# A hybrid encoder layer: a later bonus product, Pool's sums released by single uses, weights split ahead of parameters, new orders around the mixing

## What was changed

In the projection the bonus product moves from f = 3 to f = 4, and VectorE's multiplication by v (`bv`) and its store to the next part's first slot. Pool's three sums wait each for the last use of its own input instead of all for `bv` and its store. The first two weight splits stand ahead of the wait for the parameters. In the mixing the work for tile 0 stands ahead of the rounds, woven with the split of the output weights, the first product waits for the pieces of that split one by one, and the preparation of tile 1 stands between the halves of the first product. The scatters of tile 6 move to the expert stage, and there VectorE first works out which expert comes first, so that its weights are asked for before the table is made.

```diff
 # mix_out_and_route
+        first_a = (["yroot.0"] + parts("whigh", 0, 3) + on(0, "aff0 aff1 aff2 aff3") + parts("whigh", 3, 6) + ["high.0"]
+                   + parts("whigh", 6, ND))
+        first_v = (on(0, "ysum ymean ymeand ycent ysq yvar yinv ynorm") + parts("wrest", 0, 4) + on(0, "bon gated")
+                   + parts("wrest", 4, 6) + ["rest.0"] + parts("wrest", 6, ND))
...
-            for t in tiles[:-1]:
+            for t in tiles[:-2]:
                 pool.wait_ge(dves, V(f"cast.{t}"))
...
 # mix_out_and_route, ScalarE
             act.wait_ge(early_once, 64)
+            y_root(0)
+            split_w(range(3))
+            affine(0)
+            split_w(range(3, 6))
+            high(0)
+            split_w(range(6, ND))
...
 # mix_out_and_route, VectorE
+            center(0)
+            norm_y(0)
+            split_w(range(4))
+            gate_y(0)
+            split_w(range(4, 6))
+            rest(0)
+            split_w(range(6, ND))
...
 # mix_out_and_route, TensorE
                 for n in range(ND):
+                    if not t and not h:
+                        pe.wait_ge(dves, V(f"wrest{n}.0"))
...
             pe.wait_ge(early_once, 64)
+            turn_y(0)
             for r in rounds:
...
                     mix(r, 0)
+                if r == 0:
+                    turn_y(1)
                 if on_tile(r - 1):
                     turn(r - 1)
...
-                if on_tile(r + 2):
+                if r >= 0 and on_tile(r + 2):
                     turn_y(r + 2)
 # expert_rows
-            sp.wait_ge(table_made, 1)
-            e = entry(sp, EXPERT, 0, 0, EXPERTS - 1)
+            sp.wait_ge(table_step, TS("first_i"))
+            e = sp.value_load(e_first[0:1, 0:1], min_val=0, max_val=EXPERTS - 1)
             for c in range(SLOTS):
                 load(c, e)
+            sp.wait_ge(table_made, 1)
...
-            for q in range(TOP_K):
-                pool.indirect_dma_start(row_token, bass.IndirectOffsetOnAxis(ap=there[:, NT - 1, q:q + 1], axis=0),
-                                        token[:, NT - 1:NT], None).then_inc(scattered, 16)
+            for t in (NT - 2, NT - 1):
+                for q in range(TOP_K):
+                    pool.indirect_dma_start(row_token, bass.IndirectOffsetOnAxis(ap=there[:, t, q:q + 1], axis=0),
+                                            token[:, t:t + 1], None).then_inc(scattered, 16)
...
                 line("cnt", nc.vector.tensor_copy(cnt[:], hc[5][:, 0:EXPERTS]))
+                line("much", nc.vector.scalar_tensor_tensor(out=much[:], in0=cnt[:], scalar=float(P), in1=left[:],
+                                                            op0=ALU.is_gt, op1=ALU.mult))
+                line("most", nc.vector.tensor_reduce(most[:, 0:1], much[:], AX.X, ALU.max))
+                line("count_up", ts(most[:, 1:2], most[:, 0:1], -1.0, float(EXPERTS), ALU.mult, ALU.add))
+                line("first_f", nc.vector.scalar_tensor_tensor(out=most[:, 0:1], in0=most[:, 0:1], scalar=0.0,
+                                                               in1=most[:, 1:2], op0=ALU.is_gt, op1=ALU.mult))
+                line("first_i", nc.vector.tensor_copy(e_first[:], most[:, 0:1]))
 # project_and_prepare
+        behind = lambda q: (q - FIRST) // LONG - 1 if q > FIRST and (q - FIRST) % LONG == 0 else None
...
+                if behind(q) is not None:
+                    store_bonus(behind(q))
                 if f == 4:
                     store(c)
...
-                if c:
-                    pool.wait_ge(dves, V(f"bv.{c - 1}"))
-                    pool.wait_ge(kept, c * 32)
-                for x, i in (("k", K_), ("r", R_), ("v", V_)):
+                for x, i, used in (("k", K_, "kd1"), ("r", R_, "r1"), ("v", V_, "bv")):
+                    if c:
+                        pool.wait_ge(dves, V(f"{used}.{c - 1}"))
+                    if c and i == V_:
+                        pool.wait_ge(kept, c * 16)
                     pool.wait_ge(acts, A(f"out.{cols.index(c + i * RW_TILES)}"))
                     line(f"s{x}.{c}", tt(rkv[i][:], zr[i][:, 0:T], zr[i][:, 2:T + 2], ALU.add))
...
-                    dve.wait_ge(pes, M(f"bonus.{c}"))
-                    if c:
-                        dve.wait_ge(kept, c * 32)
-                    line(f"bv.{c}", mul(bon[:], psY[:], v[:]))
+            def weigh_v(c):
+                dve.wait_ge(pes, M(f"bonus.{c}"))
+                if c:
+                    dve.wait_ge(bonus_kept, c * 16)
+                line(f"bv.{c}", mul(bon[:], psY[:], v[:]))
+
+            split(0)
+            split(1)
             dve.wait_ge(par_loaded, 16 * 8)
...
-            split(0)
-            split(1)
             dve.wait_ge(edge, 1)
             for q in slots:
                 if 1 <= q <= 3:
                     shift_low(q - 1)
+                if behind(q) is not None:
+                    weigh_v(behind(q))
...
                     if not d and c:
-                        act.wait_ge(dves, V(f"bv.{c - 1}"))
+                        act.wait_ge(dves, V(f"inc1.{c - 1}"))
...
                     act.wait_ge(pes, M(f"a{d}.{c}"))
+                    if c:
+                        act.wait_ge(dves, V(f"b{d}.{c - 1}"))
...
-                elif f == 3:
+                elif f == 4:
                     pe.wait_ge(dves, V(f"q1.{c}"))
                     both(psY, k.head_ones[:], ksum)
```

More of the change, by code:

```diff
@@ L1022, in mix_out_and_route @@
         on = lambda t, text: [f"{n}.{t}" for n in text.split()] if 0 <= t < NT else []
[L1023 to L1028, removed]
-            on(r - 1, "h") + on(r + 2, "ysum ymean ymeand ycent ysq yvar") + on(r - 1, "inv m")
-            + on(r - 2, "logit max idx idf neg hot0 hot1 hot2 hot3 mask count inve gate") + on(r + 1, "bon gated")
-            + on(r + 2, "yinv ynorm") + (parts("wrest") if r == -2 else [])
-            + on(r - 3, "rank turned only to place prod dest cast") + on(r + 1, "rest") for r in rounds], [])))
@@ L1033, in mix_out_and_route @@
-        M = Steps(" ".join(sum([
-            on(r, "mix0") + on(r - 1, "turn") + on(r, "mix1") + on(r - 2, "rank") + on(r - 1, "logit") + on(r + 2, "ygate yturn")
-            for r in rounds], [])))
+        rounds = range(-1, NT + 3)
+        parts = lambda name, a, b: [f"{name}{n}.0" for n in range(a, b)]
+        first_a = (["yroot.0"] + parts("whigh", 0, 3) + on(0, "aff0 aff1 aff2 aff3") + parts("whigh", 3, 6) + ["high.0"]
+                   + parts("whigh", 6, ND))
+        first_v = (on(0, "ysum ymean ymeand ycent ysq yvar yinv ynorm") + parts("wrest", 0, 4) + on(0, "bon gated")
+                   + parts("wrest", 4, 6) + ["rest.0"] + parts("wrest", 6, ND))
@@ new lines, in mix_out_and_route @@
+        A = Steps(" ".join(first_a + sum([
+            on(r - 1, "sq root") + on(r + 2, "yroot") + on(r + 1 if r >= 0 else NT, "aff0 aff1 aff2 aff3")
+            + on(r - 2, "exp") + on(r + 1 if r >= 0 else NT, "high") + on(r - 1, "mTa mTb") for r in rounds], [])))
+        V = Steps(" ".join(["expertf", "basef"] + first_v + sum([
+            on(r - 1, "h") + on(r + 2, "ysum ymean ymeand ycent ysq yvar") + on(r - 1, "inv m")
+            + on(r - 2, "logit max idx idf neg hot0 hot1 hot2 hot3 mask count inve gate")
+            + on(r + 1 if r >= 0 else NT, "bon gated") + on(r + 2, "yinv ynorm")
+            + on(r - 3, "rank turned only to place prod dest cast") + on(r + 1 if r >= 0 else NT, "rest") for r in rounds], [])))
@@ L1036, in mix_out_and_route @@
+        M = Steps(" ".join(on(0, "ygate yturn") + sum([
+            on(r, "mix0") + (on(1, "ygate yturn") if r == 0 else []) + on(r - 1, "turn") + on(r, "mix1") + on(r - 2, "rank") + on(r - 1, "logit")
+            + (on(r + 2, "ygate yturn") if r != -1 else []) for r in rounds], [])))
         block = ctx.enter_context(nc.Block())
@@ L1109, in y_root, with split_w @@
                                                         bias=k.eps[:, 2:3], scale=1.0 / HEAD))
-            def split_w():
+            def split_w(which):
                 act.wait_ge(wo_loaded, 16)
-                for n in range(ND):
+                for n in which:
                     line(f"whigh{n}.0", nc.scalar.copy(wo_high[:, n, :], wo[0][:, n, :]))
@@ L1154, in _ @@
                     y_root(r + 2)
-                if r == -2:
-                    split_w()
-                if on_tile(r + 1):
+                if 0 <= r < NT - 1:
                     affine(r + 1)
@@ L1400, in expert_rows @@
         some = sb("psome", [P, 1])
+        left, much = sb("pleft", [P, EXPERTS]), sb("pmuch", [P, EXPERTS])
+        most, e_first = sb("pmost", [P, 2]), sb("pe_first", [P, 1], I32)
         vals = sb("pvals", [P, 6])
@@ L1434, in expert_rows @@
         V = Steps("glu0 lin0 mul0 act0 glu1 lin1 mul1 act1")
-        TS = Steps("limit expert lane cnt over extra some none first_one tailed n_tailed n_extra others swap swapped pos "
```

(22 more changed lines are left out.)

## The program it belongs to

```python
z = u @ w_in                                      # one projection, 27 column tiles of 128
# RWKV half: centred shift of z, low-rank decay w and rate a, k_dir, b_dir per direction
kk = k * k_k;  kk = kk * rsqrt(sum(kk*kk, head) + 1e-12)
bonus = sum(r * mean(k_dir) * r_k, head) * v      # added to the scan's result
o = concat((group_norm(y) + bonus) * g, attention) # g = sigmoid(gd) @ g2
h = h + o @ w_out;  m = rmsnorm(h) * g_ffn
vals, idx = top_k(m @ w_router + b_router, 4)     # 32 experts
h = h + sum over the 4 of gate * expert(m)
```

## The kernel as it stood

| | |
|---|---|
| time, median of 3 | 3476.63 us (3471.65 to 3477.21) |
| the profiled execution | 3477.96 us, span 3476.5 us |
| TensorE busy, mean granted clock | 3059.7 us (88%), 0.933 |
| VectorE, ScalarE, Pool busy | 1894.6, 1325.4, 447.4 us |
| first weight copy of the projection ends; first split starts; first product starts | 74.1; 78.6; 79.88 us |
| last instruction of Pool in the attention; first load of the mixing | 1485.3; 1489.3 us |
| last scatter issued by Pool in the mixing; first instruction of Pool in the expert stage | 1662.0; 1671.7 us |
| first expert's weights asked for; its first rows turned on TensorE | 1684.1; 1699.3 us |

### Profiler output for the unedited kernel

How to read it: one execution, slowest core, us unless ns; L and a number is a source line. 1 busy time by engine, 2 the same in 40 slices (tenths; PEclk the granted TensorE clock), 3 DMA queues, 4 the chain that set the end, 5 groups by cost and what they waited for, 6 DMA issues and landing times. The chain is left out here.

```text
span 3476.5 us, 63458 instructions
## 1 busy us (share of the span) xinstructions
PE 3059.7 (88%) x23034; PEld 2144.7 (62%) x23035; DVE 1894.6 (54%) x2693; ACT 1325.4 (38%) x1853; POOL 447.4 (13%) x606
## 2 busy tenths in 40 slices
PE   5988879999999678869399999999999999999968
PEld 3866657888888556557155545445455666666646
DVE  4355534444444367767354646446465566666655
ACT  3333323434434267635133333233334444444421
POOL 1022221111111220002200001100010000000021
PEclk8988889999999879979699999999999999999989
DMA  4122233333333410044476767567667998999973
GB/s 153 55 105 105 105 118 103 107 97 98 121 107 98 153 55 25 13 159 107 159 269 224 265 229 249 192 225 259 235 245 282 338 338 324 328 335 338 339 278 139
DMA packets 388520, 649.57 MB, mean 187 GB/s; under 512 B 44140, under 2 KB 140088, under 8 KB 387384
## 3 DMA queue, kind: packets, MB, share of 16 engines
q1 hardware_dynamic: 341480, 531.80, 43.5%
q10 hardware_dynamic: 21536, 65.02, 5.3%
q0 software_dynamic: 25424, 51.70, 4.6%
HBM read 539.05 MB, written 109.33 MB: 187 GB/s over the span
## 5 line engine op out<-in xcount | busy, mean ns | idle before, releaser
L1639 DVE TENSOR_TENSOR wrest<-wslot,whigh 128x2048 fp32r<-128x2048 f32 x264 | 586.9, 2285 | 10.7 <-ACT whigh L1556 10.0
L1556 ACT CAST whigh<-wslot 128x2048 fp32r<-128x2048 f32 x264 | 483.7, 1900 | 1.4 <-issue 1.4
L1850 PE MATMUL hc<-wslot,aTt 128*128 128x512 f32 x1024 | 455.9, 598 | 0.0
L1850 PEld LDWEIGHTS hc<-wslot,aTt 128*128 128x128 f32 x1024 | 186.8, 190 | 233.1 <-issue 212.6
L1798 PE MATMUL hc<-whigh,xparts 128*128 128x512 f32 x544 | 223.7, 411 | 0.0
L1799 PE MATMUL hc<-wrest,xparts 128*128 128x512 f32 x544 | 216.8, 399 | 0.0
L1800 PE MATMUL hc<-whigh,xparts 128*128 128x512 f32 x544 | 216.3, 398 | 0.0
L270 ACT COPY N<-pb 128x256 f32<-128x256 f32 x288 | 107.3, 373 | 278.3 <-PE pb L401 258.5
L1560 ACT ACTIVATE sig<-glu 128x512 f32<-128x512 f32 (+1 forms) x80 | 50.6, 632 | 408.7 <-DVE glu L1651 339.7
L2635 PE MATMUL zp<-u_high,winh 128*128 128x512 f32 x432 | 180.5, 418 | 18.5 <-DVE winr L2457 18.5
L1806 PE MATMUL hc<-whigh,xparts 128*128 128x512 f32 x480 | 196.3, 409 | 0.0
(11 more groups left out here) (405 smaller groups left out, 5951.3 us busy)
## 6 DMA issues: line engine op xcount, KB each, us to landing
wslot<-in_w SPq DMA_DIRECT2D x192, 2048.0 KB
expert_out<-zeros ACTq DMA_DIRECT2D x15, 2048.0 KB, 7.7
scan_ops<-res SPq DMA_DIRECT2D x8, 2048.0 KB, 10.1
opt<-scan_ops SPq DMA_DIRECT2D x64, 256.0 KB, 3.2
expert_out<-yo ACTq DMA_DIRECT2D x64, 256.0 KB, 7.3
win<-in_w_in SPq DMA_DIRECT2D x27, 512.0 KB, 4.0
byhead<-scan_ops SPq DMA_DIRECT2D x128, 64.0 KB, 2.7
wslot<-in_w_ple_gate SPq DMA_DIRECT2D x4, 2048.0 KB
```

The costliest lines, as they stand in the source:

```text
L1556: nc.scalar.copy(part_of(w_high[c], h), part_of(w[c], h)).then_inc(high_made, 1)
L1639: nc.vector.tensor_tensor(part_of(w_rest[c], h), part_of(w[c], h), part_of(w_high[c], h), ALU.subtract).then_inc(rest_made, 1)
L1850: return nc.tensor.matmul(hc[c][:], aT[:, q, :], w[c][:, q, :], start=False, stop=(q == ND - 1))
```

## Expected

TensorE was taken to bound all three places. Projection 61 us, mixing's front 10, its end 8 and first expert 5 sum to 84, less 9 for new waits: 75 us less, 3402 us, 8 in 10 between 3380 and 3432.

## Measured

Run time went down by 2.6%.

The changed kernel took 3387.19 us (median of 4, 3383.24 to 3390.74) against 3476.92 us: a ratio of 0.9741, 95% interval 0.972 to 0.9761, so 90 us less. The profiled execution has a span of 3381.7 us (before 3476.5), TensorE busy 3032.6 us (before 3059.7) at a mean granted clock of 0.946 (before 0.933). TensorE does the same 23034 products in 27 us less of busy time. The profiled execution of the changed kernel is the fastest of its four (3383.24 us), so that the profiles lie 94.8 us apart and the medians 90.

What follows compares the result with a forecast made beforehand.

Steps and rivals of the forecast that it cites:

- The main mechanism: Projection: TensorE's waits for key squares and bonus sum go, with clock and start gains, less 5 us: 61 us.
- the ends of the mixing: Mixing's front and passage to the experts: first product 10 us sooner, `pones` wait 8 less, first expert's rows 5.
- Main cause: Projection: three stalls for key squares (37.4 us, Pool's late sum) and four for the bonus sum (15.3) go: 52 us.
- TensorE's clock: Projection: TensorE runs at half clock behind a stall (0.51); without the stalls 10 us come back.
- The start: Start of the projection: splitting the weights ahead of the parameters gives about 4 us.
- The end of the projection: After the projection's last product: the last part's 4 MB of stores end closer behind it; 5 us taken off.
- The front of the mixing: Mixing's start: the 16.8 us wait for tile 0's gated values shrinks; first product near 1510, not 1520: 10 us.
- The passage to the experts: Mixing's end: four scatters fewer cut the 15.8 us `pones` wait by about 8; earlier first expert's weights give 5.
- The strongest way to the other side: Projection: Pool's sums beside VectorE's busiest slots slow it, adding 91 us to its chain; time near 3490 us.
- new waits: Taken off the whole sum of 84 us, no place named: 9 us for waits that the change might add.

## Looking back

### Why the prediction was right, and which of its terms were not

The forecast was 75 us less, 3402 us; measured were 90 us less, 3387.19 us, inside the range of 3380 to 3432 and near its fast end. The main mechanism was right: the projection brought most of the gain, for the reason given. With the projection's part of the change alone the kernel took 3398.56 us against 3477.13, 78.6 of the 90 us. That the sum came this near is in part luck: the projection was forecast 21 us too small and the ends of the mixing 8 us too large.

**Main cause.** In the projection TensorE stood still 52.7 us, three times about 12.5 us for the squares of the next part's keys and four times 3.8 us for the bonus sum. Both waits are gone. The three long ones came from one semaphore wait of Pool: its sum of k waited for the last part's bonus store and started at 237.7 us, although the sum has nothing to do with that store and the last use of the buffer it writes was over before 205. The kernel before, at the first of the three places (instructions; then the bonus stores of all four parts and their time to landing):

```profile
212.78 1.22 DVE L2450 TENSOR_TENSOR bon<-psY,rkv 128x1024 f32<-128x1024 f32 x1
...
221.02 0.58 SPq L2375 DMA_DIRECT2D scan_vals<-rkv  x1
...
225.75 1.10 SPq L2382 DMA_DIRECT2D bonus<-bon  x1
...
237.66 6.16 POOL L2424 TENSOR_TENSOR rkv<-zr 128x1024 f32<-128x1024 f32 x3 [32.44 <-issue]
```

```profile
L2382 SPq DMA_DIRECT2D bonus<-bon x4: 1097/1186/1257, 225.8 to 493.2; - x4
...
DMA to landing us min/median/max: 9.8/11.8/12.4
```

The product was ready at 214.0 us. SyncE, which takes its steps in order, came to this part's stores at 221.0 and issued the bonus store last, at 225.8; that store of 0.5 MB then landed after 11.8 us, behind 4 MB of scan operands, where the first store of the part, as large, took 5.4. So of the 23.7 us between product and sum about half is the place of the store in SyncE's program and half its landing.

With Pool's wait alone loosened, so that each sum waits for the last use of its own buffer, the kernel took 3430.63 us, 46.5 less; with the sums of k and r kept behind the bonus product and let past the stores only, 3427.1 us, 50.0 less. So the stores were the cause, as the prediction said, and the finer waits on the uses of k and r weren't needed while the bonus product came early. What is left to the 78.6 us is the later bonus product (the 27 slots took 369.9 us with Pool's wait loosened alone and 345.5 with the whole projection changed, 24.4 less for 15.2 us of waits) and the start.

**TensorE's clock: mis-sized.** Counted were 10 us for products that no longer run at half clock behind a stall; measured were 19.4 us, the difference of TensorE's busy time over the same products, 364.38 and 345.00 us. The clock was 0.51, the 1.2 GHz level, in the window behind one long stall, and 0.99 over all slots once there were no stalls. The 10 us stand for the long stalls; the four short ones cost as well: releasing Pool gave back 10 us of clock, the later bonus product another 9 (24.4 - 15.2). The bonus product itself, four passes, took 3.78 us straight behind such a stall, in the kernel before, and 1.88 us in the changed kernel:

```profile
205.24 3.78 PE L2641 MATMUL psY<-low,head_ones 128*128 128x512 f32 x4 [3.83 <-DVE low L2528]
```

```profile
202.42 1.88 PE L2686 MATMUL psY<-low,head_ones 128*128 128x512 f32 x4
```

**The start: mis-sized by a misread row.** The prediction had 4 us, from a weight copy that ended at 74.1 us to the split at 78.6. That copy was the third; the first ran from 69.09 to 70.13 us, so that the split could begin 8.5 us sooner. The row of 74.1 us in the table of the kernel before, named as the first copy's end, is the third's as well. From the first weight load to the first product the kernel before took 14.9 us, the changed one 6.6: 8.3 us. A stretch of the timeline that begins at 72 us shows the third copy as if it were the first; the first start of all 27 copies tells which it is.

**The end of the projection: wrong.** 5 us were taken off because the last part's 4 MB of stores would end behind the last product. From the last product to the scan's first load it took 12.2 us, before 13.8, and the same 12.2 in every kernel with the changed projection. Nothing was given back.

**The front of the mixing: right in place, given back later.** The first product came 9.7 us sooner (21.0 instead of 30.7 us after the first load; forecast 10), but from the first to the last product it then took 123.3 instead of 117.4 us, so that 3.8 of the 9.7 were left. Other kernels put the rest lower: from the first load to the last product it took 144.3 us here and 146.1 us in three more kernels with this front, against 147.8 to 148.5 in four with the old one, so about 2 us. The step that failed is that the first product's start would carry on. Tile 1 (the second of eight) was not ready. ScalarE, VectorE and TensorE in that stretch, changed kernel:

```profile
1433.11 0.69 DVE L1201 TENSOR_REDUCE yst<-yb 128x8 f32<-128x512 f32 x1
1436.24 0.69 DVE L1179 TENSOR_TENSOR ocat<-ocat,bvt 128x512 f32<-128x512 f32 x1 [2.45 <-ACT ocat L1125]
...
1438.88 1.23 DVE L1179 TENSOR_TENSOR orest<-ocat,ohigh 128x1024 fp32r<-128x1024 f32 x1 [0.27 <-ACT ohigh L1139]
1440.14 1.22 DVE L1179 TENSOR_TENSOR ht<-hp,xin 128x1024 f32<-128x1024 f32 x1
```

```profile
1433.89 0.30 ACT L1112 ACTIVATE yst<-yst,eps 128x8 f32<-128x8 f32 x1 [4.95 <-DVE yst L1201]
1434.22 1.93 ACT L1125 ACTIVATE ocat<-ytp,lngains 128x128 f32<-128x128 f32 x4
```

```profile
1437.71 1.16 PE L1350 MATMUL ggp<-gins,g2s 128*128 128x128 f32 x8 [0.62 <-DVE ocat L1179]
1438.70 0.62 PE L1355 MATMUL ytp<-ident,yf 128*128 128x128 f32 x4
1441.51 0.47 PE L1314 MATMUL hp<-wo_high,ohigh 128*128 128x512 f32 x1 [2.19 <-DVE ht L1179]
```

Tile 1's affine step on ScalarE (1434.22) stands in order behind the root of tile 2, which waits for tile 2's variance on VectorE (1433.11). Tile 1's rest is ready at 1440.1, and `h` of tile 0 stands behind it on VectorE, so TensorE has only the small products of the fence above between about 1437 and 1441.5 us. Before, tile 1 was prepared while TensorE waited for tile 0. From the first to the last product TensorE was busy 120.84 of 123.70 us in the changed kernel and 117.55 of 117.80 before: of the 5.9 us given back 2.6 are idle time. The other 3.3 are busy time: some of it in the first 6 us, at a granted clock of 0.62 where it was 0.92 before, some in tile 1's small products, which stood ahead of the first product before. Another order that closes the gap wasn't tried.

**The passage to the experts: moved, not won.** Forecast were 8 us from the earlier end of the mixing and 5 from the first rows. TensorE's wait for `pones`, a constant that Pool makes among the first instructions of the expert stage, did lose 9.1 us (15.8 to 6.7), and the weights were asked for 18.1 us sooner, relative to the mixing's last product; but Pool's first fetch came 29.8 us behind `pones` instead of 12.6. The term put at nothing, and the step that failed, is what the four scatters that left one block cost in the next. Four scatters issued there landed in a median of 3.7 us in the kernel before (4.5 and 6.7 us with the weights late and early), eight in 9.8 (weights late) or 14.3 us (weights early), and two copies of 2 KB queued behind them held up the fetch. All together this passage gave 1.9 us of the 13. With tile 6's scatters put back the kernel took 3385.68 us against 3387.19, no difference that the timing shows (85.9 and 86.0 us from the last product of the mixing to the second of the experts); with the weights asked for late, as before, and the scatters moved, 3388.20 us; with both undone, 3390.74 us and 90.8 us. In times these four can't be told apart. In the profiles the early weights show a gain where only four scatters stand in the expert stage: from `pones` to the second product of the experts 48.9 us, against 52.7 to 54.4 in five kernels with late weights. With eight scatters none shows (60.7 and 61.6 us).

Where the profile shows a scatter as 0.96 us on Pool, it takes four to fifteen times that to land. The Trainium skill, "Perfetto Trace Analysis", section "DMA Instruction — SWDGE (GPSIMD)", says that the end that the profiler reports for such a DMA is the end of writing its descriptors, not of moving its data; the trace agrees, with 0.96 us beside 3.7 to 14.3 us to landing.

**The strongest way to the other side** was VectorE slowed by Pool's sums running beside it, which would have added 91 us to VectorE's work. It happened on a small scale and cost nothing: VectorE's splits of weights took up to 2.80 us instead of 1.23, its busy time in the slots rose by 5 us, from 219.12 to 224.47, and TensorE was never idle there, since 224 us of work lay in 345 us of slots. The Trainium skill, "SBUF — State Buffer", section "SBUF: two separate sides", states that a VectorE instruction with two inputs in SBUF and a GpSimd instruction that reads SBUF take a shared pair of ports in turns, each for its whole length. The trace fits: in both kernels a VectorE product took 3.30 us while Pool's own products of 3.25 to 3.30 us ran, and 1.23 us alone.

The sum, by the profiles: 61 us for the projection were 81.7, since the clock gave 9 us more than counted, the start 4 and the end of the projection 7 (5 taken off and not lost, 1.6 gained). The ends of the mixing were forecast at 23 us, less 9 for new waits, and gave 5.7: not 9 but 17 us were lost there, 6 in the mixing behind its earlier first product and 11 in the passage to the experts. Another 7.4 us lie in stages that the change doesn't touch, as much as single executions differ there.

### What to carry to other kernels

Look at what releases the helper engine, not only at what the main engine waits for: here one wait of Pool on a store that was issued last in its part and landed 33 us later than Pool could have gone on made three stalls of TensorE, and loosening that one wait gave more than half of the whole gain. When stalls of TensorE go, count also the products behind each that run at half clock, short stalls included: here 52.7 us of waits were worth 72 us. At a seam between two stages an earlier start is only a gain if the second tile is ready too, and work moved behind the seam on the same queue comes back as a longer queue: of 23 us expected at such seams 5.7 came.

### What the hardware showed that was not expected

- The time to landing of scatters of 128 single words grows with their number: issued every 1.26 us on Pool, four landed in a median of 3.7 and 4.5 us and eight in 9.8 us with little other traffic; with weights being loaded it was 6.7 and 14.3 us. A Pool that looks idle (14.29 us, "issue") was waiting for its own scatters and copies to land.
- TensorE came out of a stall of only 3.8 us at the lower clock: the four matmuls behind it took 3.78 us, against 1.88 us at full clock.
- A block that ends with scatters on Pool ends late: Pool's first instruction of the next block came 8.74 us behind the last scatter's span in the kernel before, 11.04 and 11.12 us with tile 6's scatters put back, and 8.33 us in the changed kernel. In the last, VectorE ended later than the scatters (1567.67 against 1562.08 us) and Pool went on at 1570.41, so that it isn't shown there which of the two held the block.
